# Half of the tokens' expert layer dense over all experts on TensorE; the other half gathers U|V rows together

## The chip, the cores and the metric

The kernel runs on one core of one Trainium2 chip. A core has TensorE (PE), VectorE (DVE), ScalarE (ACT), GpSimd (POOL) and SyncE (SP), each with its own in-order queue, and 16 DMA engines. The metric is the device time of one execution in microseconds; lower is better.

## The reference

A transformer block over 512 tokens of width 1024, in float32: a hybrid mixer, cross attention, a product-key expert layer (PEER), then a second block with sparse and latent attention and a feed-forward part. The change touches the expert layer alone:

```python
scores = jnp.einsum("bshpd,hpnd->bshpn", q, sub_keys)       # 8 heads, 2 halves, 128 keys
s_top, i_top = lax.top_k(scores, 16)
cand = (s_top[..., 0, :, None] + s_top[..., 1, None, :]).reshape(..., 256)
cand_idx = (i_top[..., 0, :, None] * 128 + i_top[..., 1, None, :]).reshape(..., 256)
best, pos = lax.top_k(cand, 16)
idx = jnp.take_along_axis(cand_idx, pos, axis=-1)           # 128 experts a token, of 16384
gates = jax.nn.softmax(best, axis=-1)
u = expert_u[it]; v = expert_v[it]                          # rows of 1024 floats
act = jax.nn.gelu(jnp.einsum("td,ted->te", xt, u), approximate=False)
y = jnp.einsum("te,ted->td", gt * act, v)
```

A token of the 512 picks 8 x 16 = 128 experts; each expert has a U row (dotted with the token) and a V row (added with a weight).

## The kernel before

Tokens lie on the 128 partitions, in four blocks (TB = 4). Every stage is one straight program per engine, joined by semaphores; the order on each engine is the order in which its code is written. Weights come over SP's queue through a ring of three slots (`weights_to`); GpSimd splits each weight tile into a high and a low part (`split_weights`, lines 522 and 526), and the fp32r matmuls of the other stages use three products (lines 493 to 495).

The expert stage begins after the key scores (line 806, copied to SC at 1257). VectorE's `topk(n)` (1717 to 1786) finds for one head of one block the 16 best pairs, their indices (IDX) and gates (GATE); n runs over 32 pairs of block and head. The main loop `peer_*(i)` runs over the same 32, each with two groups (`par`) of GROUP = 8 selected experts. A group is: 8 indirect DMAs of GpSimd gather 128 U rows each into UR (line 2093) and 8 gather V rows into VR (2106); a gather is 512 KB. VectorE multiplies and sums each U slot with the token rows PX (1793), ScalarE takes the gelu of 8 dots (1268), VectorE multiplies with the gates (1796), ScalarE builds 8 diagonal matrices (1272), and TensorE adds diagonal times V rows in PSUM (824): per slot two f32 matmuls of 512 columns. VectorE adds the banks to H (1806). `topk(i + 2)` stands on VectorE between the two halves of a step. Each engine's next step waits for the slots: U gathers for `dots_done`, V gathers for `v_used`. ScalarE's `act_norm` and VectorE's scaling (1827, 1831) follow, then the next stage's transposes and products. Three tiles of the next stage's weights have been loaded into the ring before the loop, and GpSimd splits them after its last gather.

## Time and profile before

| | us |
|---|---|
| median of 3 runs (3550.45 to 3553.67) | 3551.71 |
| span of the profiled execution | 3545.8 |
| busy in the span: TensorE / VectorE / ScalarE / GpSimd | 2640.8 / 1718.1 / 783.9 / 1813.0 |
| moved by DMA | 658.54 MB, 186 GB/s |
| of that by the indirect gathers | 536.94 MB |

The span runs from the first to the last instruction; the time of a run holds about 6 us more. Instructions are named by line of the kernel, engine, operation and output<-input. An f32 matmul shows as two records with two weight loads (PEld). Busy times of one engine can overlap by the length of its pipeline, so start-to-start distances tell more than durations.

### The profile page before, as it was taken

Reading aid. Unit: us, or ns where it says so; the run is one execution under the profiler, and the core shown is the slowest. Engines: PE = TensorE matmul, PEld = TensorE weight load, DVE = VectorE, ACT = ScalarE, POOL = GpSimd, SP = SyncE. Lnnn points to the kernel's source line nnn. Section 1 sums busy time; section 2 is a strip of 40 time slices with the busy share of each in tenths; the row PEclk is TensorE's granted clock in tenths of the full one; section 3 lists DMA queues with packets and bytes.
Section 4 is the critical chain, followed back from the end, with each engine's and each line's share of the span. In section 5 each row is a group of like instructions: output and inputs, shape, how many; then the busy total and the mean of one; then the engine's idle time right before and its main releaser. Section 6 shows DMA issues by size and latency. Waiting matters only on the chain.

```text
span 3545.8 us, 30552 instructions
## 1 busy us (share of the span) xinstructions
PE 2640.8 (74%) x9192; PEld 1642.2 (46%) x9192; DVE 1718.1 (48%) x3616; ACT 783.9 (22%) x1705; POOL 1813.0 (51%) x1272
## 2 busy tenths in 40 slices
PE   5988798746575657566666666567989788699887
PEld 4858686632232222222222222226864345588665
DVE  3756432245656565656565665633015363355212
ACT  2132122121111111111111111112125430343221
POOL 4713483447766766676667666772520003344341
PEclk9979799977887878778777878788888889899998
DMA  2210031169888989898889889871320001122221
GB/s 100 95 48 13 23 127 46 66 216 332 329 329 320 342 326 331 323 339 328 322 324 333 336 314 340 327 289 51 112 80 1 36 1 48 60 95 95 87 92 54
DMA packets 165913, 658.54 MB, mean 186 GB/s; under 512 B 18336, under 2 KB 18848, under 8 KB 153792
## 3 DMA queue, kind: packets, MB, share of 16 engines
q0 software_dynamic: 147456, 536.94, 41.2%
q1 hardware_dynamic: 18368, 120.40, 9.6%
q8 instruction: 58, 0.95, 0.1%
q14 instruction: 31, 0.25, 0.0%
HBM read 655.17 MB, written 2.10 MB: 185 GB/s over the span
## 4 chain that ended last, share of the span: by engine, by line
PE 70%; DVE 16%; DMA 5%; issue 4%; ACT 3%; POOL 1%; DVEq 0%; POOLq 0%; ACTq 0%
PE psum L824 28%; PE psum L493 10%; PE psum L494 9%; PE psum L495 9%; DVE area L1793 7%; DMA area<-in_expert_v,XT 4%; PE psum L936 2%; PE psum L925 2%; PE psum L1051 2%; PE psum L931 1%; PE psum L875 1%; DVE H L1806 1%; ACT area L462 1%; PE psum L623 1%; DMA area<-in_expert_u,XT 1%
## 5 line engine op out<-in xcount | busy, mean ns | idle before, releaser
L824 PE MATMUL psum<-area 128*128 128x512 f32 x2048 | 1039.8, 672 | 619.3 <-ACT area L1272 404.1
L824 PEld LDWEIGHTS psum<-area 128*128 128x128 f32 x2048 | 438.1, 218 | 1220.3 <-issue 967.0
L1793 DVE CUSTOM_DVE_ANT_0 area<-area 128x1024 f32<-128x1024 f32 x512 | 610.3, 1224 | 343.6 <-DMA area<-in_expert_u,XT 318.2
L2106 POOL DMA_INDIRECT area<-in_expert_v,XT x512 | 625.7, 1222 | 170.8 <-issue 167.3
L526 POOL TENSOR_TENSOR ring_rounded<-ring,ring_rounded 128x2048 fp32r<-128x2048 f32 (+3 forms) x97 | 435.3, 4488 | 324.9 <-ACT ring_rounded L532 320.6
L2093 POOL DMA_INDIRECT area<-in_expert_u,XT x512 | 494.9, 967 | 168.3 <-issue 155.6
L522 POOL TENSOR_TENSOR ring_rounded<-ring,vec 128x2048 fp32r<-128x2048 f32 x55 | 199.9, 3634 | 668.3 <-DMA ring<-in_stream 668.3
L494 PE MATMUL psum<-area_rounded,ring_rounded 128*128 128x512 f32 (+2 forms) x968 | 373.5, 386 | 0.0
L493 PE MATMUL psum<-XT_rounded,ring_rounded 128*128 128x512 f32 (+1 forms) x904 | 356.5, 394 | 10.7 <-DVE area_rounded L545 10.7
L495 PE MATMUL psum<-XT_rounded,ring_rounded 128*128 128x512 f32 (+1 forms) x904 | 354.2, 392 | 0.0
L1268 ACT ACTIVATE XT<-XT 128x8 f32<-128x8 f32 x64 | 13.3, 209 | 1266.4 <-DVE XT L1793 1266.4
L493 PE MATMUL psum<-ring_rounded,area_rounded 128*128 128x512 f32 (+3 forms) x560 | 214.3, 383 | 41.8 <-DVE area_rounded L2006 17.4
L494 PEld LDWEIGHTS psum<-area_rounded,ring_rounded 128*128 128x128 f32 (+1 forms) x968 | 183.4, 189 | 36.1
L493 PEld LDWEIGHTS psum<-XT_rounded,ring_rounded 128*128 128x128 f32 (+1 forms) x904 | 171.2, 189 | 48.6 <-issue 11.9
L495 PEld LDWEIGHTS psum<-XT_rounded,ring_rounded 128*128 128x128 f32 (+1 forms) x904 | 171.2, 189 | 37.5
L1806 DVE TENSOR_TENSOR H<-H,psum 128x512 f32<-128x512 f32 x128 | 82.2, 683 | 217.6 <-PE psum L824 213.9
L1272 ACT ACTIVATE area<-vec,XT 128x128 f32<-128x128 f32 x512 | 156.4, 388 | 28.1 <-DVE XT L1796 28.1
L494 PE MATMUL psum<-ring_rounded,area_rounded 128*128 128x512 f32 x400 | 158.8, 397 | 0.0
L495 PE MATMUL psum<-ring_rounded,area_rounded 128*128 128x512 f32 x400 | 158.4, 396 | 0.0
L493 PEld LDWEIGHTS psum<-ring_rounded,area_rounded 128*128 128x128 f32 x560 | 107.6, 192 | 64.7 <-DVE area_rounded L2006 17.8
L469 DVE TENSOR_SCALAR stats<-stats 128x4 f32<-128x4 f32 (+1 forms) x12 | 18.6, 1552 | 215.2 <-ACT area L462 202.2
L2083 POOL COPY XT<-area 128x8 uint32 (+1 forms) x64 | 19.6, 306 | 198.6 <-PE psum L824 163.0
(351 smaller groups left out, 3173.4 us busy)
## 6 DMA issues: line engine op xcount, KB each, us to landing
ring<-in_stream SPq DMA_DIRECT2D x90, 1024.0 KB, 4.8
area<-in_expert_u,XT POOLq DMA_INDIRECT x512, 6.4
area<-in_expert_v,XT POOLq DMA_INDIRECT x512, 5.9
ring<-in_stream SPq DMA_DIRECT2D x4, 2048.0 KB, 8.3
ring<-in_stream SPq DMA_DIRECT2D x7, 512.0 KB, 3.4
ring<-in_stream SPq DMA_DIRECT2D x3, 768.0 KB, 4.2
H<-in_x SPq DMA_DIRECT2D x1, 2048.0 KB, 8.0
out<-H SPq DMA_DIRECT2D x4, 512.0 KB, 2.6
```

Source lines behind the costliest of these rows:

```text
L493: pe.matmul(out, lhs[1], rhs[0], start=start, stop=False)
L494: pe.matmul(out, lhs[0], rhs[1], start=False, stop=False)
L495: return pe.matmul(out, lhs[0], rhs[0], start=False, stop=stop)
L522: pool.tensor_tensor(high, raw, V("ones", 0, 1).to_broadcast([P, w]), ALU.mult)\
L526: pool.tensor_tensor(low, raw, high.bitcast(F32), ALU.subtract).then_inc(S("weights_split"), 1)
L824: ins = pe.matmul(psum[2 * par + k][:], DIAG[:, s, :], VR[:, s, k * 512:(k + 1) * 512], start=(s == 0), stop=(s == GROUP - 1))
L925: fin(pe.matmul(ps[:, 0:(b + 1) * P], q, k, start=True, stop=True), (name, u))
L1272: act.activation(DIAG[:, s, :], ident, ACT.Copy, scale=W8[:, par, s:s + 1])\
L1793: dve.tensor_tensor_reduce(UR[:, s, :], UR[:, s, :], PX[:, tb, :], 1.0, 0.0, ALU.mult, ALU.add, DOTS[:, par, s:s + 1]).then_inc(S("dots_do ...
L1806: dve.tensor_tensor(hs, hs, psum[2 * par + k][:], ALU.add).then_inc(S("peer_added"), 1)
L2093: pool.indirect_dma_start(UR[:, s, :], None, io["expert_u"], bass.IndirectOffsetOnAxis(IG[:, par, s:s + 1], 0))\
L2106: pool.indirect_dma_start(VR[:, s, :], None, io["expert_v"], bass.IndirectOffsetOnAxis(IG[:, par, s:s + 1], 0))\
```

## The change

Blocks 0 and 1 stay sparse, blocks 2 and 3 (256 tokens, TD) become dense.

Sparse: U and V are joined in memory (`expert_uv`, 16384 rows of 2048 floats), so one indirect DMA of 1 MB brings 128 U|V rows. There are 2 x 128 = 256 of them, into five slots UV. `sparse_step` on VectorE does the dot of expert m and the addition of expert m - 2 straight into H, with a scalar_tensor_tensor; ScalarE makes the weight between them. Gather q waits for `v_added` of q - 5.

Dense: the selected indices and gates (DSEL) are transposed to lie along tokens. GpSimd and VectorE compare them with an iota and build one-hot matrices (OH: 128 wide for the second key index, 64 wide times the gate for the first), in chunks of 4 tokens; TensorE multiplies them, one matmul of 64 columns a token, and ScalarE copies the result to GD, the gates of all experts of half of the tiles for 256 tokens. Two halves are built, one ahead of tile 0, one ahead of tile 64; each has 64 chunks. In the first half GpSimd makes the first 32 chunks and VectorE the last 32; in the second GpSimd makes the even ones and VectorE the odd ones, in two buffers.

A tile i is the 128 experts with first key index i. SP loads 512 KB of transposed U (DU) and 512 KB of V (DV), three slots each. TensorE: `up_tile` (8 f32 matmuls of 256 columns), ScalarE: gelu into AG, GpSimd: times GD, TensorE: `down_tile` (4 f32 matmuls of 512 columns, summed over all 128 tiles in four PSUM banks). The up tile runs two ahead of the down tile.

Top-k now takes two heads at once (16 pairs of heads): one sparse pair, the eight dense pairs, another sparse one, then, in front of the tiles and inside them by `PAIR_AT`, the last six. Three sparse steps stand inside each pair but the first. `TILE_STEPS` spreads 197 steps over the tiles. The ring holds DU, DV and three UV slots, so the next stage's first weights are loaded when the tiles are over.

```diff
+SPARSE_TB = (0, 1)
+DENSE_TB = (2, 3)
...
+UVS = 5
+DS = 3
+HALF_I = NKEY // 2
+CHUNK_T = 4
...
+            def up_tile(i):
+                pe.wait_ge(S(f"du_landed{i % DS}"), 16 * (i // DS + 1))
+                if i >= 2:
+                    pe.wait_ge(S("gelu_done"), i - 1)
+                for c in range(KC):
+                    ins = pe.matmul(psum[4 + i % 2][:, 0:TD], DU[:, i % DS, c, :], XD[:, c, :],
+                                    start=(c == 0), stop=(c == KC - 1))
+                ins.then_inc(S("up_done"), 1)
+
+            def down_tile(i):
+                pe.wait_ge(S(f"dv_landed{i % DS}"), 16 * (i // DS + 1))
+                pe.wait_ge(S("gated"), i + 1)
...
+            for i in range(NKEY):
+                if i == HALF_I:
+                    gates_build(1, range(BANKS_G))
+                if i + 2 < NKEY:
+                    up_tile(i + 2)
+                down_tile(i)
...
+            def tile_act(i):
+                act.wait_ge(S("up_done"), i + 1)
+                if i >= 2:
+                    act.wait_ge(S("down_done"), i - 1)
+                act.activation(AG[:, i % 2, :], psum[4 + i % 2][:, 0:TD], ACT.Gelu).then_inc(S("gelu_done"), 1)
...
+            def sparse_dot(q):
+                slot = UV[q % UVS]
+                dve.wait_ge(S(f"uv_landed{q % UVS}"), 16 * (q // UVS + 1))
+                dve.tensor_tensor_reduce(slot[:, 0:D], slot[:, 0:D], PX[:, q // SEL, :], 1.0, 0.0, ALU.mult, ALU.add,
+                                         DOT[:, q % 8:q % 8 + 1]).then_inc(S("dots_done"), 1)
+
+            def sparse_add(q):
+                b = q // SEL
+                dve.wait_ge(S("weight_made"), q + 1)
+                if q % SEL:
+                    dve.wait_ge(S("v_added"), q)
+                dve.scalar_tensor_tensor(out=H[:, b, :], in0=UV[q % UVS][:, D:2 * D], scalar=WQ[:, q % 8:q % 8 + 1],
+                                         in1=H[:, b, :], op0=ALU.mult, op1=ALU.add).then_inc(S("v_added"), 1)
...
+            def gather_to(end):
+                for q in range(gathers[0], min(end, NSP)):
+                    if q % (2 * TOPK) == 0:
+                        pool.wait_ge(S("topk_done"), 1 if q == 0 else 9 + q // (2 * TOPK))
+                    if q >= UVS:
+                        pool.wait_ge(S("v_added"), q - UVS + 1)
+                    pool.indirect_dma_start(UV[q % UVS], None, io["expert_uv"],
...
+            for i in range(NKEY):
+                if i == HALF_I:
+                    for k in range(0, CHUNKS_G, 2):
+                        hot_chunk(1, k)
+                        if k % 8 == 6:
+                            gather_to(gathers[0] + 1)
+                gate_tile(i)
+                gather_to(TILE_STEPS[i][1] + 3)
...
+                if i >= DS:
+                    sp.wait_ge(S("up_done"), i - DS + 1)
+                sp.dma_start(DU[:, i % DS, :, :], io["expert_ut"][i]).then_inc(S(f"du_landed{i % DS}"), 16)
...
+            sp.wait_ge(S("down_done"), NKEY)
+            sp.wait_ge(S("v_added"), NSP)
+            weights_to("w2_kv0")
```

TensorE's queue in the expert loop, before: a slot's two matmuls wait for its V gather and its diagonal matrix (ISA rows are loop and semaphore instructions).

```order
L822 ISA [waits diag_made]
L824 MATMUL psum0<-area 128x512 [waits v_landed0]
L824 MATMUL psum1<-area 128x512
L821 REGISTER_ALU
L824 MATMUL psum0<-area 128x512 [waits v_landed1,diag_made]
L824 MATMUL psum1<-area 128x512
```

And at the first tiles of the changed kernel, whose lines have their own numbers (895 is in `up_tile`, 904 in `down_tile`):

```order
L895 MATMUL psum4<-XT,ring 128x256 [waits gelu_done,du_landed2]
L895 MATMUL psum4<-XT,ring 128x256 x7
L904 MATMUL psum0<-ring,area 128x512 [waits gated,dv_landed0]
L904 MATMUL psum1<-ring,area 128x512
L904 MATMUL psum2<-ring,area 128x512
L904 MATMUL psum3<-ring,area 128x512
L895 MATMUL psum5<-XT,ring 128x256 [waits gelu_done,du_landed0]
L895 MATMUL psum5<-XT,ring 128x256 x7
```

TensorE now waits for SP's loads and for the gates of a whole tile instead of for gathers.

GpSimd's queue in the expert loop, before: eight gathers in a row behind one wait each.

```order
L2091 ISA [waits indices_taken]
L2093 DMA area<-in_expert_u,XT 128x1024 [waits dots_done] x8
L2083 ISA [waits v_used]
L2083 COPY XT<-area 128x8
L2106 DMA area<-in_expert_v,XT 128x1024 [waits v_used] x8
```

And from tile 0 on in the changed kernel (2328 is `gate_tile`, 2301 the joined gather); the second tile holds the first of the six pairs, so more gathers stand behind it:

```order
L2328 TENSOR_TENSOR area<-area 128x256 [waits gates_copied,gelu_done]
L2301 DMA area<-in_expert_uv,area 128x2048 [waits v_added]
L2328 TENSOR_TENSOR area<-area 128x256 [waits gelu_done]
L2301 DMA area<-in_expert_uv,area 128x2048 [waits v_added]
L2301 DMA ring<-in_expert_uv,area 128x2048 [waits v_added] x3
L2301 DMA area<-in_expert_uv,area 128x2048 [waits v_added]
L2328 TENSOR_TENSOR area<-area 128x256 [waits gelu_done]
L2301 DMA area<-in_expert_uv,area 128x2048 [waits v_added]
```

Each tile's gate multiplication stands behind the gathers of the tile ahead of it, and these wait for VectorE's additions.

## Rows read from the trace of the kernel before

**Rows 1.** Page: the last chain by engine; GB/s in 40 slices of 88.6 us.

```profile
PE 70%; DVE 16%; DMA 5%; issue 4%; ACT 3%; POOL 1%; DVEq 0%; POOLq 0%; ACTq 0%
...
GB/s 100 95 48 13 23 127 46 66 216 332 329 329 320 342 326 331 323 339 328 322 324 333 336 314 340 327 289 51 112 80 1 36 1 48 60 95 95 87 92 54
```

**Rows 2.** Windows: length, busy us (instructions) per engine, clock, DMA share, GB/s.

```profile
725.10:2391.40 1666.30, 1045.65 (x2132) 443.81 (x2129) 997.31 (x2496) 273.04 (x721) 1152.50 (x1092) 0.80 0.88 323
...
1000.00:1050.00 50.00, 31.44 (x64) 13.33 (x63) 30.14 (x75) 7.49 (x20) 34.33 (x34) 0.81 0.87 326
...
769.00:771.50 2.50, 2.50 (x4) 1.01 (x3) 0.00 (x0) 1.08 (x4) 1.88 (x3) 0.52 0.94 285
...
772.00:788.00 16.00, 11.78 (x28) 4.94 (x26) 7.35 (x12) 0.00 (x0) 12.78 (x13) 1.00 1.02 389
```

**Rows 3.** Timeline, ends of the stage: start us, us, instruction, idle before it.

```profile
725.10 0.29 DVE L1731 COPY XT<-area 128x256 f32<-128x256 f32 x1 [48.66 <-ACT area L1257]
...
736.50 0.29 DVE L1731 COPY XT<-area 128x256 f32<-128x256 f32 x1
...
747.63 0.23 DVE L1783 TENSOR_SCALAR area<-XT 128x16 f32<-128x16 f32 x1
...
749.24 1.14 POOL L2093 DMA_INDIRECT area<-in_expert_u,XT  x1 [12.40 <-DVEq L1816]
...
2390.71 0.68 DVE L1806 TENSOR_TENSOR H<-H,psum 128x512 f32<-128x512 f32 x1
...
2420.70 0.47 PE L493 MATMUL psum<-XT_rounded,ring_rounded 128*128 128x512 f32 x1 [2.53 <-DVE area_rounded L545]
```

**Rows 4.** Timeline of GpSimd's gathers, with dots on VectorE and without.

```profile
965.36 1.99 POOL L2106 DMA_INDIRECT area<-in_expert_v,XT  x1 [0.30 <-issue]
...
974.72 0.93 POOL L2106 DMA_INDIRECT area<-in_expert_v,XT  x1 [0.30 <-issue]
```

**Rows 5.** Page: DMA issues, KB each, us to landing.

```profile
ring<-in_stream SPq DMA_DIRECT2D x90, 1024.0 KB, 4.8
...
area<-in_expert_v,XT POOLq DMA_INDIRECT x512, 5.9
```

**Rows 6.** VectorE groups by form: count, busy us, mean ns, idle before.

```profile
L1793 DVE CUSTOM_DVE_ANT_0 area<-area 128x1024 f32<-128x1024 f32 x512 | 610.3, 1224 | 343.6 <-DMA area<-in_expert_u,XT 318.2 <-DVE H L1806 17.6
...
L1712 DVE SCALAR_TENSOR_TENSOR area<-H,stats,area 128x1024 f32<-128x1024 f32 x4 | 12.5, 3172 | 0.2 <-DVEq L447 0.2
...
L1831 DVE TENSOR_SCALAR area<-H,stats 128x1024 f32<-128x1024 f32 x4 | 2.7, 750 | 0.0
...
L1679 DVE TENSOR_SCALAR area<-H,stats 128x1024 f32<-128x1024 f32 x4 | 15.5, 3940 | 0.0
...
L2052 DVE SCALAR_TENSOR_TENSOR area<-area,stats 128x1024 f32<-128x1024 f32 x4 | 5.1, 1280 | 0.0
```

**Rows 7.** Timeline of VectorE: 16 tensor_scalars of 128 elements in a run.

```profile
259.46 3.23 DVE L1582 TENSOR_SCALAR area<-area,stats 128x128 f32<-128x128 f32 x16 [13.81 <-ACT stats L1146]
```

**Rows 8.** Timeline of TensorE: f32 records of 512, 256, 64 and 31 columns.

```profile
776.32 0.19 PEld L824 LDWEIGHTS psum<-area 128*128 128x128 f32 x1 [0.24 <-issue]
...
776.75 0.19 PEld L824 LDWEIGHTS psum<-area 128*128 128x128 f32 x1 [0.24 <-issue]
...
564.79 5.99 PE L755 MATMUL psum<-area 128*128 128x256 f32 x27
...
347.44 1.10 PE L709 MATMUL psum<-area 128*128 128x64 f32 x8
...
2508.76 24.54 PEld L875 LDWEIGHTS psum<-area,ring 128*128 128x128 f32 x128
```

**Rows 9.** GpSimd groups by form, columns as in Rows 6.

```profile
L522 POOL TENSOR_TENSOR ring_rounded<-ring,vec 128x2048 fp32r<-128x2048 f32 x55 | 199.9, 3634 | 668.3 <-DMA ring<-in_stream 668.3
...
L2083 POOL COPY XT<-area 128x8 uint32 x62 | 19.1, 309 | 162.1 <-PE psum L824 162.1
...
L2076 POOL TENSOR_TENSOR area_rounded<-area,area_rounded 128x512 fp32r<-128x512 f32 x8 | 10.4, 1323 | 52.5 <-ACT area_rounded L1196 32.2 <-ACT area_rounded L1169 20.3
```

More of the change, by code:

```diff
@@ new lines, in step, with settled, topk @@
+            def step(ins):
+                ins.then_inc(S("topk_step"), 1)
+                turns[0] += 1
+            def settled():
+                dve.wait_ge(S("topk_step"), turns[0])
+            def topk(n, between):
+                kind, b, h0 = PAIRS[n]
+                sc = SCB[b if kind == "sparse" else DENSE_TB[b]]
+                heads = [(e, p, sc[:, p, (h0 + e) * NKEY:(h0 + e + 1) * NKEY]) for e in range(2) for p in range(2)]
+                for e, p, src in heads:
+                    step(dve.max(TV[:, e, p, 0:8], src))
@@ L1809, in _ @@
             for hp in range(4):
                 read_out(dve, ("ps", 0, hp))
[L1811 to L1822 removed]
+            topk(0, nothing)
```

512 lines of the change are left out of this document (336 added, 176 removed).

## The prediction

> **What bounds the kernel now.** I first read the chain that ended last and the bandwidth over the 40 slices [rows 1]. TensorE carries 70% of the chain, and the largest piece, 28%, is line 824, the matmuls that sum the gathered V rows. From the tenth to the twenty-sixth slice the core moves 314 to 342 GB/s. Next come the windows [rows 2]: the expert stage lasts 1666.3 us, moves 323 GB/s with the DMA engines 88% busy, and TensorE computes for 1045.7 us of it. The stage runs from the first top-k copy at 725.1 to the end of the last addition to H, 2390.71 + 0.68 = 2391.4 [rows 3]. Everything else in the 3545.8 us span keeps its code, so the sum is about this stage and the 29.3 us behind it, up to the first product of the next stage at 2420.7 [rows 3].
>
> What holds the stage is GpSimd's issue of gathers together with VectorE. A 512 KB gather costs GpSimd 0.93 us plus 0.30 of gap, but 1.99 plus 0.30 while VectorE runs dots back to back [rows 4]; 2.29 us is two dots. Where nobody holds GpSimd back the DMA engines reach 389 GB/s [rows 2]. So neither TensorE (63% busy) nor the memory is a hard wall today, and a steady 330 GB/s comes out.
>
> **The change part by part.** Four blocks of 128 tokens become two that gather and two that are computed against all 16384 experts in 128 tiles. I follow the new stage from 725.1.
>
> *Top-k ahead of the tiles.* One head took 11.4 us, from 725.10 to the first copy of the next at 736.50, with many semaphore round trips [rows 3]. A pair of heads has twice the operations and the same round trips: I take 18 us. The first pair stands alone, 18. The second waits for the first gather: 1.4 us to issue (747.63 + 0.23 to 749.24) [rows 3] and about 6 to land [rows 5] less what the pair covers, 27 in all. Each of the following eight carries three sparse steps. A step is a dot, 1.15 us apart in a run (1224 ns each, overlapping) [rows 6], and a scalar_tensor_tensor of 1024 elements, 1280 ns alone [rows 6], so 2.4 us: 8 x (17.5 + 7.2) = 198. Sum 243. GpSimd makes half of the first one-hot chunks beside this; where ScalarE's copies and its own top-k work alternate I add 12, giving **255**. The cover here is thin: TensorE does nothing else in these 255 us.
>
> *Rest of the first gate build.* 32 chunks on VectorE, each 8 tensor_scalars, 0.19 us apart (16 in 3.23) [rows 7] and less for the 64-wide ones, so 1.5 us. TensorE needs 4 matmuls of 64 columns: two records each, 0.14 us warm (line 709, 8 in 1.10), 0.19 in a colder stretch (line 875, 128 in 24.54) [rows 8], so 1.1 to 1.6. With handovers 1.75 a chunk, 56, and 8 sparse steps, 19: **75**.
>
> *Tiles.* TensorE per tile: 8 matmuls of 256 columns and 4 of 512. An f32 matmul shows as two records. A 512-column record is 0.43 us warm (776.32 to 776.75) [rows 8], a 256-column one 0.22 (line 755, 27 in 5.99) [rows 8]. So 16 x 0.217 + 8 x 0.43 = 6.9 us, 128 tiles are **883 us**, which takes the place of 1024 such 512-column matmuls (2048 records). At the low clock, 0.52 of full, a record needs 0.83 us (3 weight loads in 2.5 us) [rows 2], so each restart after a long pause costs about 3.5. Start-up, two up tiles ahead plus one cold start: **10.5**.
>
> Transfers in these tiles: each tile takes 1 MiB of dense rows (U transposed and V, 512 KB each), and 215 of the 256 gathers of 1 MiB fall here (197 steps of the tiles and 18 of the pairs): (128 + 215) x 1.0486 = 360 MB. At 323 GB/s [rows 2] this is 1114 us, at 389 it is 925.
>
> Six top-k pairs stand inside tiles. GpSimd's in-order queue multiplies a tile's gates, then issues gathers that wait for v_added, and only then takes the next tile's gates. So TensorE's down matmul waits behind VectorE. A pair of 18 us, three steps of 7.2 and the tile's own steps of about 4 make 29; TensorE holds 5 half tiles (17 us) by then, so it stalls for some 16 with the handovers, plus 3.5 cold: 6 x 19.5 = 117. TensorE alone therefore gives 883 + 117 = 1000. During those stalls buffers fill, so stalls and transfer time overlap in part. The phase lies between 1000 and 1114 (transfers at the old pace), and I take the middle, **1057**: two chains of nearly equal length with only three slots each for U and V and five for the gathers seldom reach the longer one's bound, but the gathers are half as many to issue.
>
> *Second gate build, in the middle of the tiles.* GpSimd makes every even chunk and always writes the same buffer, so its next chunk waits until TensorE has used the last. Small GpSimd operations: a copy of 8 elements 0.2 to 0.3 us, 2048 elements with the second input a broadcast 3634 ns, 1.77 ns an element, and 512 with two inputs 1323 ns [rows 9]. Eight tensor_scalars (4 of 128, 4 of 64) are then 4 x (0.40 + 0.30) = 2.8, with gaps 3.2. Plus 1.6 for TensorE and handovers of 0.4: 5.2 a cycle, 32 cycles and 8 gathers 166 + 12 = **178**. From below, nothing of the element price: 8 x 0.2 + 1.6 + 0.4 = 3.6, 127 in all. From above, each operation waits for one of VectorE: 6.6 and 223. I take 178, since VectorE only works a third of that time.
>
> *End.* Four additions to H and the last semaphore: **5**. *Behind the stage.* Before, three tiles of next-stage weights had landed; now they are loaded when the ring is free. That is 4.8 us [rows 5] and 3.6 + 4.6 of splitting a tile, ready by +13, well inside the 29.3. But the splitting now runs beside VectorE's scaling. Four tensor_scalars cost 750 ns each alone, and 3940 each in the earlier norm where GpSimd was splitting [rows 6]: 4 x 3.2 = 13, and one more square on ScalarE: **14**.
>
> Here a rule bears on the change. A scalar_tensor_tensor takes 1280 ns alone and 3172 beside GpSimd's long operations [rows 6]. The Trainium skill, "SBUF — State Buffer", section "Who interferes with whom", says that a VectorE instruction with two SBUF inputs contends with a GpSimd one that reads SBUF, and that the second to start blocks fully. By that rule every sparse dot and add meets the gate multiplications and one-hots; the trace agrees for long operations (3172 ns), and the rival on the port below puts a time on it from rows alone.
>
> **Sum.** 255 + 75 + 10.5 + 1057 + 178 + 5 = 1580.5 against 1666.3: 85.8 less, and 14 given back, so 72 less. The profiled span is 3545.8 and the median of the runs 3551.7, 5.9 above it; the span becomes 3474 and the time **3480 us**. With each term's error the case itself covers 3430 to 3540.
>
> **Rivals.**
> *TensorE is the wall* (faster than forecast). The engines reached 389 GB/s once GpSimd was free [rows 2], and 256 gathers instead of 1024 leave it free. Then the phase is 1000 and the middle, one-hots at the low price, 130: 57 + 48 less, **3375**. Against it stands that 360 MB in 1000 us is 360 GB/s, which no long stretch shows.
>
> *Lockstep* (slower than before). The tile loop is a ring of in-order queues: U of a tile waits for the down matmul three tiles back, the gathers for v_added, the gates for the gathers. If transfers keep 323 GB/s, 1114 us, and the pair stalls are not covered by them, 117 more, the phase is 1231: 174 more than I take, **3654**. It decides at 1057 + 72 = 1129 for the phase, which is (1129 - 117) / 128 = 7.9 us a tile: above that the new kernel is slower. For it: the start of 330 us with almost no transfers has to be paid back.
>
> *The port.* GpSimd's short operations and VectorE's two-input ones block each other throughout. The middle goes to 223 (+45) and GpSimd's first 32 chunks outlast the top-k by 15 more: +60, **3540**.
>
> *That the bytes do not fall* is excluded: 1024 gathers of 512 KB are 537 MB, 256 + 128 pieces of 1 MiB are 403 MB; the old stage at 323 GB/s is 1662 us of transfers, the new one 1247, so more than 400 us are freed and the question is only how much idle time of the DMA engines is put in their place.
>
> **How the numbers follow.** Forecast 0.40, TensorE wall 0.20, lockstep 0.24, port 0.16. The predicted time is the likeliest case's, 3480. A difference of 0.2%, 7 us, is about what a measurement of this kernel can tell from none. Faster by more: 0.38 of the forecast, all of the wall, half of the port, 0.66. Within: 0.05. Slower: nearly all of lockstep and the rest of the port, 0.29. The range reaches from the wall's time, 3370, to the lockstep's, 3650, which leaves out half of each case's spread, about 0.2.
>
> **What would show it.** In the new profile: the first up tile at 725 + 330 = 1055; a tile every 8.0 to 8.3 us with TensorE above 80% busy and at full clock, and 330 GB/s or more; six gaps of 15 to 20 us, each ending with GpSimd's gate multiplication; a hole of 180 us without full tiles, in which TensorE waits for GpSimd's one-hots; VectorE's tensor_scalar behind the final norm near 3.9 us. It is wrong if the tiles take above 9 us or below 7.4, if the hole is under 130 or above 225, or if the top-k ahead is not near 255.

## The result, and the profile after

The changed kernel takes **3661.97 us** (median of 4 runs, 3643.08 to 3666.47) against 3551.08 for the kernel before: a ratio of **1.031**, 95% interval 1.028 to 1.034. It is 3% slower; 3480 was forecast, 2% faster, and the time lies above the range. The profiled run took 3659.97, its span is 3658.2, so a run holds 1.8 us more than its span; the rest of the 5.9 that the forecast added was the distance of the profiled run from the median.

The page of the changed kernel: the bandwidth in 40 slices of 91.5 us, and the last chain by engine and by line [rows 1].

```profile
GB/s 99 102 35 12 24 140 48 42 166 70 75 116 223 345 331 346 300 322 195 35 35 250 314 314 319 336 294 94 110 98 4 1 35 35 54 96 93 92 92 52
...
PE 60%; DVE 15%; POOL 11%; DMA 10%; ACT 2%; issue 2%; SPq 0%; DVEq 0%; ACTq 0%; POOLq 0%
...
PE psum L537 9%; PE psum L538 9%; PE psum L539 9%; DMA ring<-in_expert_ut 9%; PE psum L895 9%; PE psum L904 8%; POOL area L2317 5%; POOL area L2312 5%; PE psum L886 2%; PE psum L1013 2%; PE psum L1024 2%; DVE H L1970 2%; PE psum L1139 2%; P
```

GpSimd has gone from 1% to 11% of the chain, with its two one-hot instructions (lines 2312 and 2317) at 5% each, and the loads of transposed U, 9%, are new in it. The bandwidth has two holes: where nothing but top-k runs, and in the gate build in the middle of the tiles, with two slices at 35 GB/s.

The windows of the stage, one for each part of the forecast [rows 2]: length, busy us (instructions) of PE, PEld, DVE, ACT and POOL, clock, DMA share, GB/s. They are top-k ahead, the rest of the first gate build, tiles 0 to 63, the second gate build, and tiles 64 to 127 with the last additions.

```profile
730.75:1045.40 314.65, 71.90 (x362) 65.35 (x359) 209.89 (x724) 64.29 (x152) 208.67 (x286) 0.52 0.31 107
1045.40:1124.90 79.50, 58.59 (x256) 56.24 (x257) 75.67 (x280) 11.67 (x29) 6.85 (x7) 0.50 0.31 107
1124.90:1696.75 571.85, 483.27 (x1570) 312.77 (x1569) 342.16 (x603) 81.97 (x308) 226.57 (x181) 0.93 0.88 320
1696.75:1936.30 239.55, 115.72 (x513) 110.83 (x513) 89.17 (x277) 22.38 (x50) 174.55 (x259) 0.51 0.11 37
1936.30:2491.10 554.80, 471.24 (x1505) 304.23 (x1505) 294.31 (x442) 75.17 (x289) 207.03 (x164) 0.92 0.85 307
```

| part | forecast | measured | difference |
|---|---|---|---|
| work ahead of the stage (not changed) | 0 | 5.7 | +5.7 |
| top-k ahead of the tiles | 255 | 314.6 | +59.6 |
| rest of the first gate build | 75 | 79.5 | +4.5 |
| tiles, start-up in them | 1067.5 | 1124.0 | +56.5 |
| second gate build | 178 | 239.6 | +61.6 |
| end (last down tile to last addition) | 5 | 2.6 | -2.4 |
| behind the stage, above the old 29.3 | 14 | 12.2 | -1.8 |

The differences sum to 184, and the span came out 184 above the forecast 3474. Three parts carry 178 of it. The first row is no work of the change: with the same code ahead of it the stage begins between 724 and 732 us in the runs below.

What TensorE waited for (line and releaser, us, times, longest):

```profile
PE psum L886 <- POOL area L2317: 263.1, 64, 9.3
PE psum L895 <- DMA ring<-in_expert_ut: 105.0, 43, 5.6
PE psum L904 <- POOL area L2328: 64.6, 6, 16.4
```

The first row is the gate builds waiting for GpSimd's one-hots, the second up tiles waiting for U, the last the down matmuls behind the six top-k pairs.

### The profile page after: what moved, and what is told of

The parts are those of the page before. It is cut to its first block, busy times and chain, and to the rows that moved or that the text cites. A ratio compares the mean times of both kernels' runs of the same rounds, so it can differ in the third digit from the quotient of the medians.

```text
span 3658.2 us, 31113 instructions
## 1 busy us (share of the span) xinstructions
PE 2803.8 (77%) x11262; PEld 2055.3 (56%) x11262; DVE 1739.1 (48%) x3444; ACT 765.9 (21%) x1812; POOL 1498.8 (41%) x1080
## 4 chain that ended last, share of the span: by engine, by line
PE 60%; DVE 15%; POOL 11%; DMA 10%; ACT 2%; issue 2%; SPq 0%; DVEq 0%; ACTq 0%; POOLq 0%
PE psum L537 9%; PE psum L538 9%; PE psum L539 9%; DMA ring<-in_expert_ut 9%; PE psum L895 9%; PE psum L904 8%; POOL area L2317 5%; POOL area L2312 5%; PE psum L886 2%; PE psum L1013 2%; PE psum L1024 2%; DVE H L1970 2%; PE psum L1139 2%; PE psum L1019 1%; DVE ring L1962 1%
## 5 line engine op out<-in xcount | busy, mean ns | idle before, releaser
L895 PE MATMUL psum<-XT,ring 128*128 128x256 f32 x2048 | 513.7, 408 | 105.1 <-DMA ring<-in_expert_ut 105.0
L895 PEld LDWEIGHTS psum<-XT,ring 128*128 128x128 f32 x2048 | 418.0, 206 | 240.2 <-DMA ring<-in_expert_ut 146.3
L904 PE MATMUL psum<-ring,area 128*128 128x512 f32 x1024 | 473.4, 606 | 64.6 <-POOL area L2328 64.6
L886 PE MATMUL psum<-area 128*128 128x64 f32 x1024 | 237.3, 423 | 291.4 <-POOL area L2317 263.1
L2301 POOL DMA_INDIRECT ring<-in_expert_uv,area x154 | 215.8, 1402 | 564.1 <-DVE H L1970 509.8
L886 PEld LDWEIGHTS psum<-area 128*128 128x128 f32 x1024 | 224.1, 328 | 305.7 <-issue 218.9
L904 PEld LDWEIGHTS psum<-ring,area 128*128 128x128 f32 x1024 | 199.2, 195 | 265.3 <-issue 259.1
L1970 DVE SCALAR_TENSOR_TENSOR H<-ring,stats,H 128x1024 f32<-128x1024 f32 x154 | 199.7, 1297 | 272.4 <-ACT stats L1369 272.2
L1962 DVE CUSTOM_DVE_ANT_0 ring<-ring,area 128x1024 f32<-128x1024 f32 x154 | 205.7, 1336 | 91.3 <-DMA ring<-in_expert_uv,area 91.1
L2312 POOL TENSOR_SCALAR area<-area 128x128 f32<-128x128 f32 x256 | 174.0, 680 | 64.4 <-PE psum L886 58.8
```

The source lines that it names most:

```text
L886: ins = pe.matmul(bank[:, at:at + HALF_I], OH[:, k % 2, t, 0:NKEY], OH[:, k % 2, t, NKEY:], start=True, stop=True)
L895: ins = pe.matmul(psum[4 + i % 2][:, 0:TD], DU[:, i % DS, c, :], XD[:, c, :], start=(c == 0), stop=(c == KC - 1))
L904: ins = pe.matmul(psum[2 * b + k][:], AG[:, i % 2, b * P:(b + 1) * P], DV[:, i % DS, k * 512:(k + 1) * 512], start=(i == 0), stop=(i == NK ...
L1962: dve.tensor_tensor_reduce(slot[:, 0:D], slot[:, 0:D], PX[:, q // SEL, :], 1.0, 0.0, ALU.mult, ALU.add, DOT[:, q % 8:q % 8 + 1]).then_inc( ...
L1970: dve.scalar_tensor_tensor(out=H[:, b, :], in0=UV[q % UVS][:, D:2 * D], scalar=WQ[:, q % 8:q % 8 + 1], in1=H[:, b, :], op0=ALU.mult, op1=A ...
L2301: pool.indirect_dma_start(UV[q % UVS], None, io["expert_uv"], bass.IndirectOffsetOnAxis(IDX[:, q:q + 1], 0))\
```

## Where the 178 us are in the trace

**GpSimd's one-hots, in the middle.** The timeline of the changed kernel, GpSimd's chunk and then TensorE's matmuls (start us, us, what, idle before it):

```profile
1759.97 0.60 POOL L2312 TENSOR_SCALAR area<-area 128x128 f32<-128x128 f32 x1 [2.19 <-PE psum L886]
...
1764.33 0.58 POOL L2317 TENSOR_SCALAR area<-area 128x64 f32<-128x64 f32 x1
...
1767.10 0.60 POOL L2312 TENSOR_SCALAR area<-area 128x128 f32<-128x128 f32 x1 [2.19 <-PE psum L886]
...
1765.06 3.65 PE L886 MATMUL psum<-area 128*128 128x64 f32 x16 [3.48 <-POOL area L2317]
...
1772.17 3.65 PE L886 MATMUL psum<-area 128*128 128x64 f32 x16 [3.47 <-POOL area L2317]
```

GpSimd's eight instructions run from 1759.97 to 1764.91, 4.9 us where I had 3.2, and the next chunk starts 7.13 us after this one. TensorE's 16 records of two chunks take 3.65 and then wait 3.48 for GpSimd. 32 such cycles are 228 us. Every fourth chunk of GpSimd stands beside a sparse step of VectorE and takes 6.6 us instead of 4.9 (its cycle 8.78), which makes 13 more, and the forecast had 12 there for the gathers. By form, GpSimd and then VectorE, with the columns of [rows 9]:

```profile
L2317 POOL TENSOR_SCALAR area<-area 128x64 f32<-128x64 f32 x256 | 182.2, 712 | 6.4
...
L2312 POOL TENSOR_SCALAR area<-area 128x128 f32<-128x128 f32 x256 | 174.0, 680 | 64.4 <-PE psum L886 58.8 <-DMA area<-in_iota 5.2
```

```profile
L1992 DVE TENSOR_SCALAR area<-area 128x64 f32<-128x64 f32 x256 | 85.6, 334 | 2.3
...
L1989 DVE TENSOR_SCALAR area<-area 128x128 f32<-128x128 f32 x256 | 77.1, 302 | 152.9 <-PE psum L886 152.9
```

On VectorE the same instruction takes half as long, 302 and 334 ns beside 680 and 712.

**GpSimd's one-hots, ahead of the tiles.** The last instruction of a top-k pair on VectorE (line 1950), for the last two pairs, and the dots between them (line 1962):

```profile
996.94 0.21 DVE L1950 TENSOR_TENSOR area<-stats,XT 128x32 f32<-128x32 f32 x1
...
1011.16 1.22 DVE L1962 CUSTOM_DVE_ANT_0 area<-area 128x1024 f32<-128x1024 f32 x1 [10.96 <-DMA area<-in_expert_uv,area]
...
1027.07 1.23 DVE L1962 CUSTOM_DVE_ANT_0 ring<-ring,area 128x1024 f32<-128x1024 f32 x1 [7.99 <-DMA ring<-in_expert_uv,area]
...
1041.07 1.23 DVE L1962 CUSTOM_DVE_ANT_0 ring<-ring,area 128x1024 f32<-128x1024 f32 x1 [6.08 <-DMA ring<-in_expert_uv,area]
...
1045.17 0.19 DVE L1950 TENSOR_TENSOR area<-stats,XT 128x32 f32<-128x32 f32 x1
```

The first pairs with three sparse steps last 21.7 us, before the chunks start. This one lasts 48.2, and VectorE is idle for 10.96 + 7.99 + 6.08 = 25 us in it: its dots wait for gathers, and those stand in GpSimd's queue behind two or three chunks each. The last four pairs ahead of the tiles last 43.8, 48.6, 48.1 and 48.3, together 102 us more than four of 21.7. The forecast let the chunks run beside the top-k at no cost but 12 us.

**U in the tiles.** SP's issues (line 2406 is V of one tile, 2396 U of the next) and TensorE (904 down, 895 up):

```profile
1286.71 0.33 SPq L2406 DMA_DIRECT2D ring<-in_expert_uv  x1
...
1287.08 0.44 SPq L2396 DMA_DIRECT2D ring<-in_expert_ut  x1
...
1289.97 3.60 PE L904 MATMUL psum<-ring,area 128*128 128x512 f32 x8
...
1296.15 5.19 PE L895 MATMUL psum<-XT,ring 128*128 128x256 f32 x15 [2.59 <-DMA ring<-in_expert_ut]
```

U is issued 0.37 us behind V, and V waited for a down tile. TensorE has only one more up tile and one down tile to do, 6.9 us, before it needs this U. The page's row on this issue (KB, median us to landing) shows what that has to cover:

```profile
ring<-in_expert_ut SPq DMA_DIRECT2D x128, 512.0 KB, 6.5
```

6.5 us in the median, beside gathers of 1 MB that take 7.5. A third of the 126 loads inside the tiles come too late: 43 waits, 105.0 us. This one cost 2.59, and the up tile behind it took 5.41 instead of 3.62: the granted clock was 0.68 of full in it, and 1.00 in the tiles on either side. The 43 up tiles behind such a wait take 4.69 us in the mean, the other 85 take 3.62 in the median.

**Behind the stage**: scaling on VectorE, and the first product of the next stage [rows 3].

```profile
2494.23 19.41 DVE L2038 SCALAR_TENSOR_TENSOR H<-H,stats,XT 128x1024 f32<-128x1024 f32 x4 [0.21 <-DVEq L491]
...
2517.61 6.60 DVE L2042 TENSOR_SCALAR area<-H,stats 128x1024 f32<-128x1024 f32 x4
...
2532.63 0.47 PE L537 MATMUL psum<-XT_rounded,ring_rounded 128*128 128x512 f32 x1 [2.54 <-DVE area_rounded L589]
```

Four tensor_scalars take 6.60 where they took 2.7, and not 15.5 as in the other norm of [rows 6]. The four scalar_tensor_tensors ahead of them took 11.76 in the kernel before, with GpSimd's splitting beside the first two, and now 19.41 beside it all the way. The part is 41.5 us long instead of 29.3.

## The experiments

Twelve runs. The first four each start from the changed kernel, the others say which edits they join; the changed kernel is at 3662 (1.031), the ratios are to the kernel before, and "less" is against the kernel that a run starts from.

### 1. SP's queue: the V load of tile i - 2 behind the U load of tile i

```diff
                 if i >= DS:
                     sp.wait_ge(S("up_done"), i - DS + 1)
                 sp.dma_start(DU[:, i % DS, :, :], io["expert_ut"][i]).then_inc(S(f"du_landed{i % DS}"), 16)
...
-                if i >= DS:
-                    sp.wait_ge(S("down_done"), i - DS + 1)
-                    sp.dma_start(DV[:, i % DS, :], io["expert_uv"][i * P:(i + 1) * P, D:2 * D])\
-                      .then_inc(S(f"dv_landed{i % DS}"), 16)
+                if i >= DS + 2:
+                    load_v(i - 2)
+            load_v(NKEY - 2)
+            load_v(NKEY - 1)
```

(`load_v` is the three removed lines for a tile of its argument.)

> SyncE now issues the V load of tile i-2 behind the U load of tile i, so a U load waits only for its slot (the up matmul three tiles back) and no longer stands behind the wait for a down matmul. Theory queue order: TensorE's 105 us of waits for expert_ut in the changed kernel come from the late issue; nearly all of them and some restarts at the low clock go: 60 to 120 us less, 3540 to 3600 us. Rival bandwidth: the DMA engines are 95% busy in most windows between the pairs, an earlier issue only moves the wait to the V loads or the gathers: within 20 us of 3660.

Measured: **3508.42** (2 runs), 0.989 [0.986, 0.992]: 153 less by an edit that moves the V load and its wait, more than the 60 to 120 expected. Windows of the two tile phases, then TensorE's waits:

```profile
1117.60:1630.40 512.80, 460.28 (x1570) 302.24 (x1569) 341.14 (x603) 82.52 (x310) 204.52 (x182) 0.94 0.93 357
...
1868.30:2338.40 470.10, 439.50 (x1505) 287.64 (x1504) 290.11 (x439) 74.12 (x287) 179.76 (x164) 0.96 0.93 360
```

The tiles take 512.8 + 470.1 = 983 instead of 1124, at 357 and 360 GB/s instead of 320 and 307, and no wait for U is left. Of the 141 us, 105 are these waits and 55 are TensorE's own time: the same matmuls take 899.8 us in place of 954.4, with a granted clock of 0.94 and 0.96 in place of 0.93 and 0.92; 18 went back into the pairs' stalls. Some 6 of the 153 are the start of the stage and not the edit. U's median time to landing has gone up to 8.4 us, and no matmul waits for it. SP's issues in this kernel (2395 is V, 2401 U) show why:

```profile
1281.77 0.33 SPq L2395 DMA_DIRECT2D ring<-in_expert_uv  x1
...
1285.23 0.33 SPq L2401 DMA_DIRECT2D ring<-in_expert_ut  x1
```

U is now issued when its slot's up tile ends, and three down tiles and two up tiles, some 17 us, lie between that and its use. The same bytes go through the same slots, so what held the tiles back was the place of a wait in SP's queue. TensorE's waits for the one-hots (261.9) stand as before, and those behind the pairs have grown (82.5).

### 2. ScalarE's queue: a tile's sparse weights ahead of the gelu of two tiles on

```diff
-                if i + 2 < NKEY:
-                    tile_act(i + 2)
                 if i in PAIR_AT:
                     pair_steps_act(PAIR_AT[i])
                 for _ in range(*TILE_STEPS[i]):
                     sparse_act()
+                if i + 2 < NKEY:
+                    tile_act(i + 2)
```

> ScalarE makes the sparse weights of tile i ahead of the gelu of tile i+2 (which waits for the down matmul of tile i) instead of behind it. Theory lockstep: VectorE waits 435 us for weights, GpSimd 790 us for VectorE's additions, so gathers are issued late and in bursts; with weights early VectorE's wait falls below 150 us and the tiles get 30 to 80 us shorter: 3580 to 3630. Rival bandwidth: VectorE's waits shrink but tiles stay at the same pace: 3650 to 3665.

Measured: **3588.07** (2 runs, 3578.03 and 3598.10), 1.012 [1.005, 1.018], 74 less. `tile_act(i + 2)` waits for down tile i, so the weights behind it came a tile late, and with them VectorE's additions, the gathers and the gates. TensorE's wait behind the pairs fell from 64.6 to 29.6, that for U from 105.0 to 93.7. The time lies in the range that the theory gave; its step on VectorE does not hold as it stood, as the wait for weights fell from 435 to 280 us and not below 150.

### 3. All one-hots on VectorE

`hot_chunk` is called for every chunk on VectorE, and for none on GpSimd; TensorE waits for `hot_dve` alone, and its whole first build, with ScalarE's copies, comes after both transposes.

```diff
-            for k in range(CHUNKS_G // 2, CHUNKS_G):
+            for k in range(CHUNKS_G):
                 hot_chunk(0, k)
...
                     for k in range(CHUNKS_G):
-                        if k % 2:
-                            hot_chunk(1, k)
+                        hot_chunk(1, k)
```

> All one-hot chunks are made on VectorE, none on GpSimd. Theory flat price: a tensor_scalar on GpSimd costs 0.59 us whatever its width, a chunk 5.3 us, against 1.75 on VectorE. First build: pairs 5 to 9 fall from 48 to 22 us each (as pairs 1 to 4), 32 more chunks on VectorE add 56, together 50 to 70 less; second build: from 240 us to 64 x 1.75 + 20 = 132, 108 less. Sum about 160 to 180 less, 3490 us. Rival TensorE: at the low clock the 4 matmuls of a chunk and ScalarE's copies hold the build, 2.5 us or more a chunk: 60 to 90 less, 3580.

Measured: **3532.33**, 0.996 [0.993, 0.999], 130 less, between the 160 to 180 of the theory and the 60 to 90 of the rival. TensorE in the second build (line 881) and its wait for U in the tiles:

```profile
1704.06 3.68 PE L881 MATMUL psum<-area 128*128 128x64 f32 x16 [0.34 <-DVE area L1985]
...
PE psum L890 <- DMA ring<-in_expert_ut: 112.0, 42, 5.5
```

Two chunks take 4.02 us (1704.06 to 1708.08) instead of 7.13, and TensorE works for 3.68 of them: one engine makes all the chunks faster than two did half each. From its first matmul to the start of its last the second build falls from 237.8 to 140.3 us, and the first up tile comes 38 us earlier, though TensorE now has no one-hot beside the top-k; that second part is what fell short of the 50 to 70 expected. In the tiles the waits for U are about as before (112.0), those behind the pairs a little longer (75.9).

### 4. The last six top-k pairs left out

Pairs 10 to 15 become copies of the first pair's indices and gates, with their three sparse steps kept; what is computed differs in that.

```diff
                 kind, b, h0 = PAIRS[n]
+                if n >= 10:
+                    at = b * SEL + h0 * TOPK
+                    for _ in range(3):
+                        between()
+                    step(dve.tensor_copy(IDX[:, at:at + 2 * TOPK], IDX[:, 0:2 * TOPK]))
+                    settled()
+                    dve.tensor_copy(GATE[:, at:at + 2 * TOPK], GATE[:, 0:2 * TOPK]).then_inc(S("topk_done"), 1)
+                    return
```

> Leaves out the top-k of the last six pairs of heads (their indices and gates are copied from the first pair, so the output is not the reference's); gathers, dots and additions stay. Theory stalls: each of the six pairs costs TensorE about 11 us of wait for the gate multiplication and 3.5 at the low clock, 87 in all, and the transfers don't make it up: 70 to 100 us less, 3570. Rival absorbed: the transfers of the skipped time are needed anyway: 0 to 30 less, 3640.

Measured: **3641.69** (2 runs), 1.027 [1.023, 1.031], only 20 less: the rival's time, not the theory's 3570.

38 us of waits behind GpSimd's gates went (64.6 to 26.3), and 29 us of waits for U came (105.0 to 133.7). As long as a third of the U loads come late, a pause for another reason seems to be partly one in which U catches up; that is read from these two rows and not shown by itself.

### 5. The first and the third together

> Both edits at once: the V loads' new place in SyncE's queue (3508 alone, 153 less than the changed kernel) and all one-hots on VectorE (3532 alone, 130 less). If the two cost the tiles and the gate builds separately, as I think (U arriving late; GpSimd's flat price of an instruction), they add up: 3508 - 130 = 3378, 3365 to 3400. Rival, one shared limit, the transfers: with U early the tiles already take 340 GB/s or more, and buffers that fill in the long pause of the middle gate build are lost when the pause gets shorter. Then the second edit brings half, 3440.

Measured: **3378.06**, 0.952 [0.950, 0.954], as the first theory had it: 3508.42 - 129.6 is 3378.8. So the two causes add up, and no common limit shows behind them. The ends of two of the top-k pairs on VectorE (here line 1943):

```profile
877.52 0.19 DVE L1943 TENSOR_TENSOR area<-stats,XT 128x32 f32<-128x32 f32 x1
...
899.22 0.19 DVE L1943 TENSOR_TENSOR area<-stats,XT 128x32 f32<-128x32 f32 x1
```

21.7 us each to the end: the 48.2 of the changed kernel were GpSimd's chunks ahead of the gathers and nothing of the top-k.

### 6. The first three together

> The same and ScalarE's weights ahead of the gelu of two tiles on. Alone that took 74 off, most of it from the pairs' stalls (64.6 to 29.6) and U. Behind the other two, stalls of some 80 for six pairs remain, of which it should take half: 3378 - 40 = 3340, 3320 to 3365. Rival: with the U loads early, the transfers bind, and what it takes from the pairs comes back as waits for DMA: 3370 to 3385, no gain on the pair of edits.

Measured: **3344.71**, 0.942 [0.941, 0.944], 33 less again; the theory said 40. The wait behind the pairs goes from 83.6 to 48.6.

### 7. The pairs left out, with U early

The edits of 1 and 4.

> The V loads' new place, and the last six top-k pairs are left out (their indices and gates are copies of the first pair's, so the output is not the reference's). In the changed kernel leaving them out brought only 20, and waits for U rose by 29. Theory: the pairs' stalls were hidden behind U loads that were late anyway; with U early they stand on the path, so nearly all of 82.5 us of waits and some cold matmuls come off: 3508 - 80 = 3428, 3415 to 3450. Rival: what absorbs them is the bandwidth itself, the transfers catch up while TensorE stalls; then 3490, and waits for DMA appear.

Measured: **3473.09**, 0.978 [0.976, 0.980]: 35 less than with the pairs in place, 80 expected; it lies between the theory's range and the rival's 3490. The direction holds (20 with U late, 35 with U early), the amount fell, and the trace says in part why. GpSimd and then TensorE around the tile of a former pair (2337 is the gate multiplication, 2310 the gather):

```profile
1275.04 0.91 POOL L2337 TENSOR_TENSOR area<-area 128x256 f32<-128x256 f32 x1
...
1294.68 0.73 POOL L2337 TENSOR_TENSOR area<-area 128x256 f32<-128x256 f32 x1
...
1295.55 5.82 PE L904 MATMUL psum<-ring,area 128*128 128x512 f32 x8 [7.51 <-POOL area L2337]
```

Between two gate multiplications, 19.6 us apart, stand five gathers of the three steps I had left in and the tile's own, four of them waiting for an addition. Of the 82.5 us of waits 42.7 remain: about half of a pair's stall is its top-k, the other half its sparse steps and the order of GpSimd's queue. No wait for U came back on TensorE. That does not clear the DMA side of the other half: the chain through this stall runs over one gather that took 10.80 us from issue to landing, where the median of this run is 8.9. Whether bandwidth or only the time to landing stands behind it is left open by this run; with 64 MB fewer to move (experiment 8), and the top-k in place, gathers land in 7.0 us instead of 8.8 and the pairs' waits stay at 83.3.

### 8. 64 MB fewer to move, with U early

The edit of 1, and all V loads of the tiles but the first three are left out; TensorE multiplies stale rows, and what is computed differs in that.

> The V loads' new place, and all V loads but the first three left out, so 64 MB fewer move and TensorE multiplies stale rows (the output is not the reference's). Theory: the order of the queues binds and not the bytes, so with U early the tiles hang on TensorE and the pairs' stalls: 3508 less 0 to 20. Rival: the bytes bind; 65.5 MB at 340 to 360 GB/s are 185 us of transfers, and the tiles fall until TensorE's 6.9 us a tile binds: 3508 - 80 to - 100, near 3420.

Measured: **3511.94**, 0.990 [0.988, 0.992], the same as 3508.42 with the loads. The window of tiles 0 to 63:

```profile
1119.70:1630.00 510.30, 457.53 (x1566) 301.73 (x1566) 343.72 (x603) 82.05 (x308) 221.67 (x179) 0.95 0.78 294
```

510 us as before, at 294 GB/s in place of 357; the other half has 469.5. With U early, the bytes do not bind the tiles.

### 9. GpSimd's one-hots half as wide

The edit of 1, and 64 and 32 columns instead of 128 and 64; the rest keeps old values, and what is computed differs in that.

```diff
-                    pool.tensor_scalar(OH[:, k % 2, t, 0:NKEY], IOTA, DSELT[:, 1, col:col + 1], None, ALU.is_equal)\
+                    pool.tensor_scalar(OH[:, k % 2, t, 0:NKEY // 2], IOTA[:, 0:NKEY // 2], DSELT[:, 1, col:col + 1], None, ALU.is_equal)\
...
-                    ins = pool.tensor_scalar(OH[:, k % 2, t, NKEY:], IOTA[:, HALF_I * half:HALF_I * (half + 1)],
-                                             DSELT[:, 0, col:col + 1], DSELT[:, 2, col:col + 1],
+                    ins = pool.tensor_scalar(OH[:, k % 2, t, NKEY:NKEY + HALF_I // 2],
+                                             IOTA[:, HALF_I * half:HALF_I * half + HALF_I // 2],
+                                             DSELT[:, 0, col:col + 1], DSELT[:, 2, col:col + 1],
```

> The V loads' new place (3508), and GpSimd's one-hot instructions half as wide: 64 and 32 columns in place of 128 and 64; the other columns keep old values, so the output is not the reference's. Theory: the price is that of an instruction (588 ns at 128 columns, 572 at 64, the fastest of each), so nothing falls: 3508, 3495 to 3515. Rival, the price that my prediction used, 0.2 us and an amount for each element (0.40 and 0.30 us): 4 x 0.10 + 4 x 0.05 = 0.6 us less a chunk, 64 chunks, 38 us: 3470.

Measured: **3438.45**, 0.969 [0.968, 0.971], 70 less, below the rival's 3470 too. My theory of a price for the instruction whatever its width fell. I had it from two rows that differ in two things. The same lines at full width (experiment 1) and here (count: shortest/median/longest ns, first and last start, form):

```profile
L2312 POOL TENSOR_SCALAR area<-area x256: 588/602/1644, 832.6 to 1861.6; 128x128 f32<-128x128 f32 x128
...
L2317 POOL TENSOR_SCALAR area<-area x256: 572/586/2522, 834.0 to 1862.3; 128x64 f32<-128x64 f32 x128
```

```profile
L2312 POOL TENSOR_SCALAR area<-area x256: 428/439/1388, 836.3 to 1789.7; 128x64 f32<-128x64 f32 x128
...
L2317 POOL TENSOR_SCALAR area<-area x256: 465/476/2645, 837.4 to 1790.4; 128x32 f32<-128x32 f32 x128
```

Line 2312 compares; line 2317 compares and multiplies. With one operation, 64 columns take 428 ns and 128 take 588: 2.5 ns a column on 268. With two, 32 take 465 and 64 take 572: 3.3 ns a column on 358. So the price that I had used has the right form and is too low in both parts. The saving agrees: 4 x 0.160 + 4 x 0.107 = 1.07 us a chunk, 68 for the 64 chunks.

### 10. Half as many one-hots on GpSimd

The edit of 1, and GpSimd makes only the last two of a chunk's four tokens, so four instructions instead of eight; what is computed differs in that.

```diff
-                for t in range(CHUNK_T):
+                for t in range(2, CHUNK_T):
```

> The V loads' new place (3508), and GpSimd makes the one-hots of two of a chunk's four tokens, 4 instructions a chunk in place of 8; the other two tokens keep old values, so the output is not the reference's. Theory: the number of instructions sets GpSimd's chunk. 4 x 0.68 = 2.7 us less for each: 32 in the middle, 87, and 32 ahead of the tiles, of which the top-k pairs (24 to 27 each then) leave about 70: 3350, 3340 to 3385. Rival: GpSimd's time there is mostly waiting for VectorE's dots and additions, which stay; then half of it, 3430.

Measured: **3361.14**, 0.947 [0.946, 0.949], 147 less (158 expected). The second build goes from 236.5 to 163.8 us and the first up tile starts 72 us earlier. GpSimd's own instructions set the length of both, and the rival (waiting for VectorE, 3430) is out.

### 11. A fourth queue: GpSimd multiplies the gates ahead of the gathers of the tile before

```diff
                 gate_tile(i)
-                gather_to(TILE_STEPS[i][1] + 3)
+                if i:
+                    gather_to(TILE_STEPS[i - 1][1] + 3)
+            gather_to(NSP)
```

> The three edits together (3345) and a fourth: GpSimd multiplies a tile's gates ahead of the gathers of the tile before it, so that no down matmul stands behind a gather that waits for VectorE. Theory: of the 48.6 us that six down matmuls wait for GpSimd, and their cold matmuls, most comes off: 3345 - 40 = 3305, 3290 to 3325. Rival: the gathers are issued a tile later, VectorE waits longer for them (258 us of waits for gathers in the three-edit kernel, none of it late on TensorE's path now), and a pair that gets longer gives the same back: 3345 to 3360.

This goes on top of the edits of 1, 2 and 3.

Measured: **3340.88**, 0.941 [0.940, 0.943], 4 less than with three, which these runs can't tell from nothing; 40 were expected. ScalarE (1391, the gelu), TensorE (890 an up tile) and TensorE's wait:

```profile
1255.83 0.36 ACT L1391 ACTIVATE area<-psum 128x256 f32<-128x256 f32 x1
...
1256.33 5.51 PE L890 MATMUL psum<-XT,ring 128*128 128x256 f32 x16 [8.57 <-ACT area L1391]
...
PE psum L890 <- ACT area L1391: 46.9, 6, 11.1
```

The wait for GpSimd is gone, and in its place six up tiles wait for the gelu of a tile, which in ScalarE's queue stands behind the last weight of the pair. The rival I had named (gathers come late, 3345 to 3360) gave nearly this time, but TensorE's waits name another cause.

### 12. The gelu ahead of the pair's weights, in the six tiles alone

```diff
                 if i in PAIR_AT:
+                    tile_act(i + 2)
                     pair_steps_act(PAIR_AT[i])
                 for _ in range(*TILE_STEPS[i]):
                     sparse_act()
-                if i + 2 < NKEY:
+                if i + 2 < NKEY and i not in PAIR_AT:
                     tile_act(i + 2)
```

> The four edits with one thing put back: in the six tiles that hold a top-k pair, ScalarE makes the gelu of two tiles on ahead of the pair's weights, not behind them (in the 122 others it stays behind the tile's weights). In the four-edit kernel TensorE's wait for GpSimd's gates was gone, and in its place stood 46.9 us, 6 times, up tiles that wait for that gelu: ScalarE's queue had taken over from GpSimd's. Theory: with both out of the way TensorE has work for another 20 us when a pair begins, and the six waits go: 3341 - 45 = 3296, 3285 to 3315. Rival: the pair then ends later, since its weights wait for the gelu, or the V slots fill up and another wait of the same length stands there: 3330 to 3345.

This goes on top of experiment 11.

Measured: **3338.63** (5 runs), 0.941 [0.940, 0.942], no gain on 3340.88 that can be told; the theory's 3296 fell, and the time is the rival's.

TensorE's wait is back at GpSimd's gates, 41.5 us in six times. That the pair's gathers, one tile later, now stand ahead of the next gates is what the code's order says; no run took them away, so that is argued and not shown. This is the fastest kernel of the case, 5.9% under the kernel before and 8.8% under the changed one, and it leaves nothing out.

## Why the prediction was wrong, point by point

**Second gate build, 178 forecast, 239.6 measured.** The step that failed is the price of a tensor_scalar on GpSimd, "4 x (0.40 + 0.30) = 2.8, with gaps 3.2". It measures 0.60 and 0.585 in the median, 4.9 us for eight. I had built it from a copy of 8 elements (0.3) and a tensor_tensor of 2048 [rows 9]; the base of 0.2 and 1.77 ns an element are those of other operations, and experiment 9 has 0.27 to 0.36 and 2.5 to 3.3. The bound from above, 223, was under the measurement too: it was made from a wait for VectorE on top of the wrong price, not from a higher price. The dearer row was there: 1323 ns for 512 elements with two inputs [rows 9] is 2.6 ns an element, and with the copy's 0.31 us eight instructions would come to about 4.5 us, an estimate, near the 4.74 of the medians. The structure, one buffer, GpSimd's chunk plus TensorE's use of it in series, was right: 4.94 + 2.19 = 7.13 a cycle.

**Top-k ahead, 255 forecast, 314.6 measured.** The top-k itself was priced too high: without the chunks it is 15.5 us for the first pair, 23.0 for the second and 21.7 for the others, where I had 18, 27 and 24.7, together 31 less than forecast. What failed is "GpSimd makes half of the first one-hot chunks beside this". They are not beside it: gathers stand in the same queue, and VectorE's dots wait for them. That made the last four pairs 102 us longer where 12 were priced; the 31 hid a part of it, so the difference of 59.6 is 90 less 31. I looked for who uses the engine and not for who is queued behind it.

**Tiles, 1057 and 10.5 forecast, 1124 measured.** TensorE's 883 was right: an up tile starts every 6.89 us where nothing is late, as this piece of the last experiment shows, and 128 x 6.89 is 882.

```profile
1257.66 3.62 PE L890 MATMUL psum<-XT,ring 128*128 128x256 f32 x16
...
1264.55 3.62 PE L890 MATMUL psum<-XT,ring 128*128 128x256 f32 x16
```

The pairs' stalls were priced at 16 each and 3.5 for the restart at the low clock; the trace has 64.6 / 6 = 10.8, and the down tile behind takes 5.8 us in the mean instead of 3.6, so 2.2. Those terms were too high. The step that failed is the other bound, "transfers at the old pace", 1114 at 323 GB/s, and the middle between the two. The tiles ran at 314 GB/s and looked like it. But experiment 1 moves the same bytes at 357 to 360, and experiment 8, with U early, takes 64 MB away and gains nothing. The 141 us between 1124 and 983 come from U loads that wait in SP's queue behind a V load's wait for a down tile: 105 of waits, and 55 of slower matmuls behind them, less 18 that the pairs' stalls took back. The diff shows that order, and the prediction names "U of a tile waits for the down matmul three tiles back" in the lockstep rival; it was not turned into time there: 6.9 us from issue to use against some 6 to land [rows 5].

**The rest.** The first gate build on VectorE was forecast at 75 and took 79.5; behind the stage 14 and 12.2, though the 13 of it that I gave to the tensor_scalars fell mostly on the scalar_tensor_tensors, 19.41 instead of 11.76; that the bytes fall held: 525 MB in all where there were 659, 133 fewer, as 537 less 403 had it. Of the signs that the prediction named, two of its own for being wrong came: the hole above 225 us and the top-k not near 255. The tiles went at 8.8 us and 314 GB/s, outside the 8.0 to 8.3 us and under the 330 GB/s of the forecast, but inside the 7.4 to 9 that it allowed.

**The rivals.** Lockstep's 3654 is near the measured time by chance. It asks for a tile phase of 1129 or more to be slower; the phase was 1124, and it left the gate build and the top-k untouched, where 121 us came from. The port's places were right, the middle and GpSimd's first chunks, but more by the price of GpSimd's own instructions than by contention with VectorE: of the 0.680 and 0.712 us that these take in the mean, 0.60 and 0.585 is the median; the difference, an estimate of what contention adds, is 0.8 us a chunk beside 1.9 of price (4.74 less the 2.8 assumed). Ahead of the tiles a chunk takes 5.7 in the mean, so there 1.0. TensorE as the wall was not reached; with the two queues put right and the one-hots on VectorE (experiment 6) the tiles take 948, of which 882 is TensorE.

## What to carry to other kernels

Read each in-order queue for what stands behind a wait: the load of U behind the wait of V cost 141 us, with neither bytes nor slots short, and one line moved gave it back. Time from issue to use, in the work of the consumer that lies between, is to be set against time to landing for every load. A small instruction on an engine where no row shows its form needs a wide price band, up to the dearest row at hand (here the price came out at 1.7 times the assumed one), and when an engine gets more work, the question is whose work waits behind it in its queue, here the gathers. A bandwidth read in a stretch that is bound otherwise is not a limit; the test is to take bytes away.

## What the runs showed of the hardware

**GpSimd's tensor_scalar in f32**, the shortest of each form (experiments 1 and 9): 428 ns for 64 and 588 for 128 columns with one operation, 465 for 32 and 572 for 64 with two. VectorE takes 302 in the mean for 128 columns with one operation and 334 for 64 with two, where GpSimd's means are 680 and 712. **Beside VectorE** it shows steps. VectorE, then GpSimd, in the first gate build:

```profile
1028.22 1.38 DVE L1970 SCALAR_TENSOR_TENSOR H<-area,stats,H 128x1024 f32<-128x1024 f32 x1
...
1029.53 0.74 DVE L1906 MAX8 XT<-XT 128x8 f32<-128x256 f32 x2
...
1027.37 1.40 POOL L2312 TENSOR_SCALAR area<-area 128x128 f32<-128x128 f32 x1
...
1028.76 1.31 POOL L2317 TENSOR_SCALAR area<-area 128x64 f32<-128x64 f32 x1
...
1030.04 0.60 POOL L2312 TENSOR_SCALAR area<-area 128x128 f32<-128x128 f32 x1
```

The compare that starts at 1027.37, while VectorE does its dot, takes 1.40 and ends 0.5 us after the dot; the next one takes 1.31 and ends 0.5 after the scalar_tensor_tensor; beside the one-input MAX8 from 1029.53 on it is 0.60 again. The Trainium skill, "SBUF — State Buffer", section "Who interferes with whom", has it that a VectorE instruction with two inputs in SBUF contends with a GpSimd one that reads SBUF, and that the later one blocks fully. The trace agrees, and gives a size: a chunk beside a sparse step takes 6.6 us instead of 4.9, and over all chunks the estimate above is 0.8 us of a mean of 5.6.

**The core's DMA** holds 371 to 380 GB/s over stretches of 458 to 490 us in the tiles of experiments 6 and 12, with 1 MB gathers and 512 KB loads mixed and the engines 95 to 97% busy; in the stage before, 323 GB/s was the mean and 389 was seen for 16 us [rows 2].
